# Relative-position bias rows stored once a head and doubled in memory, in steps tied to the first projection

### What does this kernel compute?

```python
rel_own = q_pos[:, None] - (qblk * MOBA_BLOCK + blk_ar)[None, :]
bias_own = table_h[:, t5_bucket(rel_own)]
s_own = jnp.einsum("bhqd,bhld->bhql", q_c, k_own).astype(jnp.float32) * scale + bias_own
s_own = jnp.where(rel_own >= 0, s_own, NEG_INF)
```

### What was edited?

The row of each head is stored once (12 KB in all). Seven copies from memory to memory double the stored rows, 1 to 2, 2 to 4, up to 64 to 128 a head; each waits for the copy before it and for a count of finished units (`unit_done`), three units further each time. The skewed read is done head by head, each held back by one unit more. VectorE waits for all eight reads.

```diff
-            dve.wait_ge(bias_loaded, 16)
+            dve.wait_ge(bias_loaded, 16 * HEADS)
...
-            pool.dma_start(bias_rows.ap(), bias_row[:, :].unsqueeze(1).to_broadcast([HEADS, P, CAUSAL]))\
-                .then_inc(bias_stored, 16)
-            pool.wait_ge(bias_stored, 16)
-            shifted = bass.AP(tensor=bias_rows.ap().tensor, offset=P - 1,
-                              ap=[[CAUSAL - 1, P], [P * CAUSAL, HEADS], [1, T]])
-            pool.dma_start(bias[:, :, :], shifted).then_inc(bias_loaded, 16)
+
+            pool.wait_ge(unit_done, 8)
+            pool.dma_start(bias_rows.ap()[:, 0, :], bias_row[:, :]).then_inc(bias_stored, 16)
+            for i in range(7):
+                n = 1 << i
+                pool.wait_ge(bias_stored, 16 * (i + 1))
+                pool.wait_ge(unit_done, 8 + 3 * (i + 1))
+                pool.dma_start(bias_rows.ap()[:, n:2 * n, :], bias_rows.ap()[:, 0:n, :]).then_inc(bias_stored, 16)
+            pool.wait_ge(bias_stored, 16 * 8)
+            for h in range(HEADS):
+                pool.wait_ge(unit_done, 32 + h)
+                shifted = bass.AP(tensor=bias_rows.ap().tensor, offset=h * P * CAUSAL + P - 1,
+                                  ap=[[CAUSAL - 1, P], [1, T]])
+                pool.dma_start(bias[:, h, :], shifted).then_inc(bias_loaded, 16)
```

### What did one profiled run look like?

One profiled execution on the slowest core, in us unless ns is written; L12 is line 12 of the kernel. 1 busy time (PEld: TensorE's weight loads), 2 busy tenths in 40 slices (PEclk: granted clock), 3 DMA queues, 4 the chain that ended last, 5 costly groups with the idle time before them and its releaser, 6 DMA issues.

```text
span 2017.3 us, 30900 instructions
## 1 busy us (share of the span) xinstructions
PE 1933.7 (96%) x10974; PEld 1677.7 (83%) x10974; DVE 1266.3 (63%) x1498; ACT 969.9 (48%) x1120; POOL 90.9 (5%) x115
## 2 busy tenths in 40 slices
PE   4999999999999999999999799999999999999795
PEld 3888888888888888888888588888888888888584
DVE  5555555666667888875555776556556655655855
ACT  3444545555445555565444444444444444444452
POOL 1000000000000111100001100000000000001011
PEclk8999999999999999999999899999999999999897
DMA  7655555555555655546555255555555655555252
GB/s 190 214 187 169 175 175 170 185 187 187 188 187 167 228 167 175 169 164 205 190 186 188 93 185 187 190 177 197 188 188 180 200 186 190 180 195 179 83 178 92
DMA packets 99536, 359.19 MB, mean 178 GB/s; under 512 B 11384, under 2 KB 11512, under 8 KB 99488
## 3 DMA queue, kind: packets, MB, share of 16 engines
q1 hardware_dynamic: 97056, 351.32, 52.6%
q0 software_dynamic: 2272, 7.12, 1.5%
q10 hardware_dynamic: 160, 0.14, 0.0%
HBM read 354.82 MB, written 3.70 MB: 178 GB/s over the span
## 4 chain that ended last, share of the span: by engine, by line
PE 90%; DVE 5%; DMA 2%; ACT 2%; issue 1%; POOL 0%; DVEq 0%; SPq 0%; ACTq 0%; POOLq 0%
PE ps L1227 58%; PE ps L1229 30%; DMA w_raw<-w_stream 2%; DVE merged L660 1%; DVE w_lo L593 1%; ACT w_hi L291 1%; DVE x_T L666 1%; DVE rs L624 1%; PE ps L1370 0%; DMA x_T<-x_in 0%; DVE ev L633 0%; DVE xs L798 0%; POOL group_sq L1184 0%; POOL group_sq L1181 0%; ACT right L304 0%
## 5 line engine op out<-in xcount | busy, mean ns | idle before, releaser
L1227 PE MATMUL ps<-act,w_hi 128*128 128x512 f32 x5008 | 1769.2, 397 | 28.6 <-DVE act L639 26.7
L1229 PE MATMUL ps<-act,w_lo 128*128 128x256 f32 x5008 | 1405.8, 281 | 0.0
L1227 PEld LDWEIGHTS ps<-act,w_hi 128*128 128x128 f32 x5008 | 943.7, 188 | 252.9 <-DVE act L639 28.5
L593 DVE TENSOR_TENSOR w_lo<-w_raw,w_hi 128x1024 fp32r<-128x1024 f32 x662 | 815.6, 1244 | 500.2 <-ACT w_hi L291 497.2
L1229 PEld LDWEIGHTS ps<-act,w_lo 128*128 128x128 f32 x5008 | 948.9, 189 | 0.2
L291 ACT ACTIVATE w_hi<-w_raw 128x1024 fp32r<-128x1024 f32 x662 | 690.2, 1055 | 533.2 <-PE ps L1229 510.6
L304 ACT ACTIVATE right<-ps 128x512 f32<-128x512 f32 x180 | 107.0, 597 | 278.1 <-PE ps L1229 277.8
L605 DVE TENSOR_TENSOR ev<-ps,right 128x512 f32<-128x512 f32 x72 | 49.7, 691 | 74.9 <-ACT right L304 74.9
L605 DVE TENSOR_TENSOR right<-ps,right 128x512 f32<-128x512 f32 x56 | 38.7, 692 | 60.1 <-ACT right L304 60.1
L1227 PE MATMUL ps<-y_sc,w_hi 128*128 128x512 f32 x128 | 45.5, 395 | 0.0
L1227 PE MATMUL ps<-y_att,w_hi 128*128 128x512 f32 x128 | 45.5, 395 | 0.0
(11 more groups left out here) (175 smaller groups left out, 774.1 us busy)
## 6 DMA issues: line engine op xcount, KB each, us to landing
w_raw<-w_stream SPq DMA_DIRECT2D x662, 512.0 KB, 3.6
a_rows<-decay_rows POOLq DMA_DIRECT2D x8, 512.0 KB, 6.8
x_T<-x_in SPq DMA_DIRECT2D x4, 512.0 KB, 6.4
out<-x_T SPq DMA_DIRECT2D x8, 256.0 KB, 2.0
bias_rows<-bias_row POOLq DMA_DIRECT2D x1, 1536.0 KB, 36.2
bias<-bias_rows POOLq DMA_DIRECT2D x1, 1024.0 KB, 8.3
p_T<-p_in POOLq DMA_DIRECT2D x1, 256.0 KB, 6.7
consts<-consts_in ACTq DMA_DIRECT2D x1, 136.0 KB, 5.6
```

The lines of the kernel that those rows point to most:

```text
L593: dve.tensor_tensor(wlo[:, s, :], raw[:, s, :], whi[:, s, :], ALU.subtract)\
L1227: pe.matmul(out_, whi[:, s, at_:at_ + P], a.rearrange("p a t -> p (a t)"), start=first and i == 0, stop=False)
L1229: mm = pe.matmul(out_[:, T:2 * T], wlo[:, s, at_:at_ + P], a[:, 0, :], start=False, stop=last and i == len(kts) - 1)
```

### How fast was the old version?

| what | value |
|---|---|
| time, median of 3 runs | 2015.73 us (2012.24 to 2020.38) |
| profiled execution, its own span | 2017.3 us, granted TensorE clock 0.984 |
| TensorE matmul busy | 1933.7 us (96%), 10974 matmuls |
| VectorE busy | 1266.3 us (63%) |
| ScalarE busy | 969.9 us (48%) |
| GpSimd busy | 90.9 us (5%) |
| moved by DMA | 359.19 MB, 178 GB/s |

### What did the forecast say?

TensorE was taken as the bound, short of weights at the start while the bias store landed. 2015.7 - 12.8 (stall gone) + 1.5 (copies) = 2004.4 us; predicted 2004.5 us, range 1998.5 to 2013 us.

### Faster or slower?

Change in run time: -0.61%.

With the change the kernel takes 2004.08 us (median of 4 runs, 2002.02 to 2006.82) against 2015.97 us before (median of 4 runs, the three of the table and one more): a ratio of 0.9939, 95% interval 0.9928 to 0.9951. That is 11.9 us, or 0.6%. The profiled execution has a span of 2003.6 us against 2017.3 us.

The account below looks back on a forecast made before the run.

Parts of the forecast that it names:

- The size of the stall: In the first 50 us, 73 matmul records lost at 0.175 us each, idle time and lower clock included: 12.8 us.
- That the move takes the stall away: At the start, no large store runs until eight units are done, so TensorE's stall and the lower clock after it go.
- That four slots absorb a slow transfer: Beside the later copies, four weight slots, 11 us of work, absorb most of the delay from an 18 us copy.
- The price of the copies: After eight units: last copy of 768 KB some 18 us by the old store's rate; 1.5 us charged.
- The skewed reads: Last read released eight units ahead of the attention stage, some 22 us for a read that took 8.3 us whole.
- the slower outcome: Last two copies hold up weight loads, TensorE stalls twice, 2 x 12.8 us: 2028 us; chance of slower overall 0.06.
- The pace of 0.175 us a matmul: TensorE from 75 us on, fully busy: 25 us for 143 matmul records, used to size the lost records.

Follow-up runs that it names:

- the broadcast copy from memory to memory: Kernel before, its broadcast store replaced by each head's row stored once, then one early copy writing it 127 times a head: 2004.64 us, ratio 0.9937.

### Why was the prediction right on the time and wrong on the reason?

The prediction gave 2004.5 us, faster, and 2004.08 us was measured. It reckoned that the stall of the start goes with the store moved out of that stretch (12.8 us), and charged 1.5 us for what the copies would do to the weights later on. The number held because the diff changes the moment and the form together, and the 12.8 us are the same whichever of the two takes the stall away. It was the form.

**The main cause.** Before, one store of 1536 KB read eight partitions of SBUF 128 times each. It took 36.2 us, and weight loads issued beside it landed in 22.5 us (median) where they land in 3.2 us without it. TensorE, with the first four units worked through and the next load not there, stood idle for 9.1 us and then ran at the lower of its two clocks for a while. With the same store at nearly the same moment, but read from 128 partitions 8 times each, the store landed in 7.7 us, the stall was gone and the kernel took 2004.94 us, within the scatter of the changed kernel's 2004.08 us. So it is the form of the store that cost the 12 us, not its bytes and not its moment: where eight partitions are no longer its source, the stall is gone.

**The size of the stall: right.** It was counted as 73 missing matmul records at 0.175 us, 12.8 us. At the end of the projection's twelfth unit (its third block of four) the kernel after is 13.1 us ahead, 0.3 us of it from a first matmul that came earlier. The clock is part of this: in the profile before, the granted clock was 0.76 from 35 to 40 us, where TensorE stood idle, and 0.50, the level of 1.2 GHz, from 40 to 45 us, where it took up work again:

```profile
35.00:40.00 5.00, 0.00 (x0) 0.00 (x0) 1.50 (x2) 1.06 (x1) 0.00 (x0) 0.76 0.49 79
40.00:45.00 5.00, 2.25 (x7) 1.96 (x8) 2.60 (x6) 1.71 (x3) 0.00 (x0) 0.50 0.61 144
```

**That the move takes the stall away: wrong.** With the old store merely held back until eight units were done, the kernel took 2019.49 us (ratio to before 1.0015, interval 1.0005 to 1.0025): TensorE then idled 11.6 us between 50 and 100 us. With the new copies and no holding back at all it took 2005.42 us (0.9940, 0.9921 to 0.9959). Of the two parts of the diff, the new form carries the gain; the waits for finished units carry none that shows.

**That four slots absorb a slow transfer: wrong as a rule.** They did not absorb the store held back, beside which loads took 22.3 us (median). They did absorb what the copies caused: with the copies at the start loads took at most 9.8 us, and TensorE had no gap.

**The price of the copies: mis-sized.** By the old store's rate the copy of 768 KB was put at some 18 us, and 1.5 us were charged. It landed in 7.1 us, and TensorE was busy 25.00 of 25.00 us beside it, so the charge is nil as far as a profile shows. The skewed reads came in time as well: the last was issued at 131.6 us, and the bias is first used at 160.4 us. The rate of a store from eight partitions said nothing about a copy from memory to memory. For the same reason the slower outcome that the prediction named, 2028 us by two stalls under the last two copies, had no ground.

**Why eight partitions are slow: partly open.** The queue of the store moved 1.20 MB in 25 us, 48 GB/s, and held the transfer engines for 152 us of engine time (added over the 16 engines) for each MB, against 52 us for the same rows from memory and 50 us from 128 partitions. The Trainium skill, on the page "SBUF — State Buffer", section "Door 1: The DMA port swizzle", says that a transfer's rate depends on how many of SBUF's 16 ports its partitions reach, at about 27.2 GB/s each, and puts partitions 0 to 3 and 4 to 7 on one port each. An estimate by that page is 2 x 27.2 = 54 GB/s for the eight rows; the trace agrees in size, with 48 GB/s, and 46 GB/s with the store held back (1.56 MB in 34 us).

The number of transfer engines may have a part too. The store from eight partitions and the broadcast copy from memory both have eight heads as their outermost dimension and held under half of the engines (45.6% and 36.0% of the 16); the store from 128 partitions held 65.5%. The Trainium skill, on the page "DMA: Bandwidth & Descriptors", section "Rules for kernel authors", states that an outermost dimension under 16 keeps a transfer to at most that many engines. The trace agrees: of the old store no more than eight packets were under way at once for 99% of the time from 15 to 44 us, of the copy from memory for 90% of its time, while the store from 128 partitions had 15 or more under way for more than half of its time. So few engines alone are not the main cause: the copy from memory had the same outermost eight, took 15.4 us and left no gap (2004.64 us). But the step from 15.4 to 7.7 us may come from there; no run parts it from the source. Nor did a run store from eight partitions with another outermost dimension, so whether the eight partitions stall TensorE without the eight engines is open.

Why weight loads wait so long beside the store is not shown either, but the records point at the engines. The weights' own packets took hardly longer beside it (53 and 45 us of engine time for a MB, against 45 us without a store). And from 15 to 44 us, with a weight load pending throughout, no more than eight packets of any kind were under way for 60% of the time. That would fit loads that wait for the engines which the store holds, while the others have nothing to do; the records do not name a packet's engine.

**A match that is partly luck.** The stall's 12.8 us less the charge of 1.5 us make 11.3 us, and the runs gave 11.9 us; with the charge at nil the sum would have been 2002.9 us, within the range of the runs too. In the two profiles the projection also ran at another pace: 101.68 us for 36 units before, 99.76 us after, TensorE busy throughout. With the store held back its last 28 units took 77.57 us, the pace of after (36 x 77.57 / 28 = 99.7 us). So the slower pace does not come with the old store. Only one execution of the kernel before was profiled, and no run showed the cause. The pace of 0.175 us a matmul, by which the stall was sized, was taken from this slower stretch.

### What carries over to other kernels?

A store that broadcasts rows from a few SBUF partitions can be slow for its bytes and slow the loads beside it, here from 3 to 22 us; fill the rows in all 128 partitions, or store them once and copy them from memory to memory. Before moving such a transfer to a quieter moment, look at what share of the DMA engines it holds for a MB beside its neighbours: a transfer that is slow by its form can cost as much at another place, as it did here (2019.49 us with the old store held back). A price for a new transfer should come from a row with the same kind of source and target, not from the transfer that it replaces.

### What was not expected of the hardware?

The same 1536 KB, in packets of the same size, landed in 36.2 us from eight partitions and in 7.7 us from 128. And 1524 KB written as 127 copies a head of one row in memory landed in 15.4 us in the middle of the start without costing TensorE anything.
